# Gate products of an attention layer: 12 jobs of 512 columns in place of 24 jobs of 256

**Profiler page.** How to read it: one execution, slowest core, us unless ns; L and a number is a source line. 1 busy time by engine, 2 the same in 40 slices (tenths; PEclk the granted TensorE clock), 3 DMA queues, 4 the chain that set the end, 5 groups by cost and what they waited for, 6 DMA issues and landing times. The chain is left out here.

```text
span 1877.0 us, 22240 instructions
## 1 busy us (share of the span) xinstructions
PE 1684.2 (90%) x8995; PEld 1320.9 (70%) x8995; DVE 877.6 (47%) x1367; ACT 462.8 (25%) x779; POOL 36.8 (2%) x59
## 2 busy tenths in 40 slices
PE   4997989997799987989999899994998999799995
PEld 2555879456499976768786699963776877499972
DVE  0634975334355540028654555534007664555536
ACT  2102232111244421002320344411002221244420
POOL 0002010000000000000000000000000000000000
PEclk8987989665899997999999899996999999899997
DMA  9421110331345406331232455504432322445420
GB/s 360 155 90 45 46 46 2 108 117 46 134 146 196 150 0 220 129 135 50 85 135 90 179 182 194 197 8 148 158 135 70 111 90 90 179 177 182 182 87 22
DMA packets 102162, 228.80 MB, mean 122 GB/s; under 512 B 5441, under 2 KB 13761, under 8 KB 101313
## 3 DMA queue, kind: packets, MB, share of 16 engines
q1 hardware_dynamic: 99056, 219.80, 32.9%
q10 hardware_dynamic: 3024, 7.90, 1.1%
HBM read 226.64 MB, written 1.05 MB: 121 GB/s over the span
## 5 line engine op out<-in xcount | busy, mean ns | idle before, releaser
L814 PE MATMUL psum<-xT,ring 128*128 128x256 f32 (+1 forms) x1504 | 338.0, 386 | 10.4 <-issue 9.6
L814 PEld LDWEIGHTS psum<-xT,ring 128*128 128x128 f32 (+1 forms) x1504 | 274.1, 186 | 63.8 <-issue 15.2
L586 PE MATMUL psum<-channels_rounded,work_rounded 128*128 128x256 f32 x1536 | 284.6, 286 | 2.7 <-DVE work_rounded L654 2.7
L623 DVE TENSOR_TENSOR work_rounded<-ring,work_rounded 128x1024 fp32r<-128x1024 f32 x192 | 222.4, 1220 | 103.1 <-ACT work_rounded L614 102.9
L597 PE MATMUL psum<-work_rounded 128*128 128x512 f32 x1152 | 265.7, 390 | 0.0
L586 PEld LDWEIGHTS psum<-channels_rounded,work_rounded 128*128 128x128 f32 x1536 | 244.7, 195 | 5.0 <-issue 4.1
L597 PEld LDWEIGHTS psum<-work_rounded 128*128 128x128 f32 x1152 | 214.7, 188 | 43.6
L614 ACT ACTIVATE work_rounded<-ring 128x1024 fp32r<-128x1024 f32 x192 | 187.6, 1049 | 175.2 <-PE psum L597 108.3
L586 PE MATMUL psum<-work_rounded 128*128 128x256 f32 x768 | 219.3, 286 | 0.0
L586 PEld LDWEIGHTS psum<-work_rounded 128*128 128x128 f32 x768 | 149.4, 195 | 0.8
L1216 DVE RECIPROCAL work<-work 128x256 f32<-128x256 f32 x48 | 84.1, 1753 | 1.6
(11 more groups left out here) (353 smaller groups left out, 1966.8 us busy)
## 6 DMA issues: line engine op xcount, KB each, us to landing
ring<-in_w_in SPq DMA_DIRECT2D x22, 2048.0 KB, 8.1
ring<-in_w_ff SPq DMA_DIRECT2D x16, 2048.0 KB, 8.0
ring<-in_w_ff_in SPq DMA_DIRECT2D x16, 2048.0 KB, 7.7
ring<-in_w_ff_out SPq DMA_DIRECT2D x16, 2048.0 KB, 7.8
ring<-in_w_mod SPq DMA_DIRECT2D x12, 2048.0 KB, 8.0
ring<-in_w_out SPq DMA_DIRECT2D x6, 2048.0 KB, 8.0
ring<-in_w_up SPq DMA_DIRECT2D x4, 2048.0 KB, 9.0
ring<-in_w_ple_gate SPq DMA_DIRECT2D x4, 2048.0 KB, 8.0
```

The lines of the kernel that those rows point to most:

```text
L586: mm = pe.matmul(psum[:, 4 + 2 * half + q, i * SEQ:(i + 1) * SEQ], w1[pw][:, k, m * P:(m + 1) * P], y[py][:, k, :], start=((k, n) == (0, 0 ...
L623: dve.tensor_tensor(parts.low[i % 2][:, at], ring[:, SLOT * (n % RING) + 1024 * c: SLOT * (n % RING) + 1024 * (c + 1)], exact(parts.high[i ...
L814: mm = pe.matmul(ps[base:base + m, at:at + SEQ], unit[:, k, col:col + m], yT8[:, k, :], start=(k == 0), stop=(k == KC - 1))
```

**Timings so far.**

- median of 3 runs: 1878.1 us (1873.81 to 1878.79)
- the profiled execution, its own time: 1878.79 us
- its span in the profile: 1877.0 us
- TensorE (PE) busy: 1684.2 us, 90% of the span
- VectorE (DVE) busy: 877.6 us, 47%
- ScalarE (ACT) busy: 462.8 us, 25%
- mean granted TensorE clock: 0.913
- reciprocal of the gates, DVE, 128x256, 48 times: 84.1 us, mean 1753 ns

**Task.**

```python
def second_block(x, p, w_in, ...):
    for i in range(DEPTH_2):                      # 2 layers, x is 256 x 1024
        h = x @ w_in[i]
        (fq, fk, fv, ff_logit, sq, sk, sv, dq, dk, dv, iq, ik, iw, g) = split_cols(h)
        ...
        o_fox = fox_attention(fq, fk, fv, log_f)              # 6 heads
        o_sb = stick_breaking_attention(sq, sk, sv)           # 5 heads
        o_dsa = dsa_attention(dq, dk, dv, iq, ik, iw)         # 5 heads
        gates = jax.nn.sigmoid(g.reshape(b, s, N_BRANCH, D_MODEL))   # 3 x 1024 channels
        merged = (gates[:, :, 0] * (o_fox @ w_up_fox[i])
                  + gates[:, :, 1] * (o_sb @ w_up_sb[i])
                  + gates[:, :, 2] * (o_dsa @ w_up_dsa[i]))
        x = layer_norm(DEEPNORM_ALPHA * x + merged @ w_out[i], ln1_g[i], ln1_b[i])
        ...
```

**Modification.** A gate job now covers 256 of the gate channels in place of 128: two groups of 8 matmuls fill both halves of a PSUM bank (512 columns), one Exp empties them, and one add and one reciprocal over 512 columns follow. There are 12 such jobs; steps 0 to 11 hold one each, and steps 12 to 15 hold none. The order of the channels and the loads stay; a slot of the ring is free after two jobs in place of four.

```diff
-GATE_JOBS = 24
+GATE_JOBS = 12
 
 def attention_schedule():
...
-        first = 3 * n // 2
-        steps += [("gate", str(g)) for g in range(first + n % 2, min(first + n % 2 + 2 - n % 2, GATE_JOBS))]
+        if n < GATE_JOBS:
+            steps.append(("gate", str(n)))
         if last:
             steps.append(("V", last))
...
-                    last_use.update({f"g{u}": f"gate_{4 * u + 3}" for u in range(6)})
+                    last_use.update({f"g{u}": f"gate_{2 * u + 1}" for u in range(6)})
...
                             elif kind == "gate":
                                 n = int(name)
-                                w.done(channels(ps, 0, landed(f"g{n // 4}"), (n % 4) * P, P))
+                                u = landed(f"g{n // 2}")
+                                channels(ps, 0, u, 2 * (n % 2) * P, P)
+                                w.done(channels(ps, SEQ, u, (2 * (n % 2) + 1) * P, P))
...
-                                r.read(f"gate_{n}", act.activation(sig[:, SEQ * n:SEQ * (n + 1)],
-                                                                   r.open(f"gate_{n}", SEQ), ACT.Exp, scale=-1.0))
+                                r.read(f"gate_{n}", act.activation(sig[:, 512 * n:512 * (n + 1)],
+                                                                   r.open(f"gate_{n}"), ACT.Exp, scale=-1.0))
...
                             r.after(f"gate_{n}")
-                            g = sig[:, SEQ * n:SEQ * (n + 1)]
+                            g = sig[:, 512 * n:512 * (n + 1)]
                             do(dve.tensor_scalar(g, g, 1.0, None, ALU.add))
                             step(dve.reciprocal(g, g))
```

**Outcome.** New time over old: 1.0132, so slower.

| | before | after |
|---|---|---|
| median | 1875.95 us (1872.48 to 1878.79, 4 runs) | 1899.17 us (1897.86 to 1905.82, 4 runs) |
| ratio, with its 95% interval | | 1.0132 (1.01 to 1.0164) |
| span of the profiled execution | 1877.0 us | 1897.4 us |
| granted clock over the span | 0.913 | 0.903 |
| reciprocals of the gates on VectorE | 84.1 us | 80.5 us |

The kernel became slower by 23.2 us between the medians, and by 20.4 us between the two profiled spans.

What follows compares the result with a forecast made beforehand. TensorE, nearly always busy in the attention stage, was taken as the bound. Two layers of 9.4 lost waiting, less 3.0 gained, plus 1.5 for the clock, about 16 us on 1878.1, gave 1894 us, range 1885 to 1903.

Steps and rivals of the forecast that it cites:

- The gain in the stick-breaking steps: Attention stage, TensorE waiting for stick-breaking weights: waits of 2.00, 2.00 and 0.48 us become about 0.48 each, giving back about 3.0 us a layer.
- The waits of the bare steps: Steps 12 to 15, dsa heads without gate matmuls: TensorE stands 2.4 us before each V product, 9.4 us a layer.
- The last sigmoid: End of VectorE's work in the attention stage: now twice as long, it still fits ahead of the first up-product.
- The clock: TensorE's granted clock around the four gapped steps 12 to 15: running lower should cost about 1.5 us a layer.
- The sum: Whole kernel: two layers of 9.4 - 3.0 + 1.5, about 16 us, added to 1878.1 us.
- The way to the other side: Steps 12 to 15: waits of only 0.75 us each balance the gain; one clock dip fewer gives about 1875 us; faster 0.05.

**Why the prediction was right, and which term was too small.**

The change made the kernel slower, from 1875.95 to 1899.17 us, 1.0132 times the time before (95% interval 1.01 to 1.0164). The forecast was 1894 us, slower with a chance of 0.89, and its range of 1885 to 1903 us holds the measured median.

**The main cause.** The gate matmuls are what TensorE does while the other engines carry a head from its scores to its weights. The change moves them into steps 0 to 11 and leaves steps 12 to 15 with none (the bare steps), and there TensorE stands idle for 2.36, 2.03, 2.00 and 2.01 us in the first layer, and about as long in the second. Behind the first of these gaps its granted clock falls, to 0.52 over 20.7 us. With the new places alone, and the jobs as narrow as before, the kernel took 1.0153 times the time before; with the wide jobs but a gate job in every step it took 0.9965 times (0.9938 to 0.9992). So the places are the cause, and the wide job is not.

**The gain in the stick-breaking steps was forecast at 3.0 us a layer and was 3.4.** Before, two of these steps had one narrow gate job and a wait of 2.00 us for the weights; a third had two and waited 0.48 us, and the forecast put all three at 0.48 us. With a wide job in each the waits went from 4.48 to 1.11 us. They came out below 0.48 us each, 0.27 to 0.28 us, as VectorE's work on a wide job is shorter than on two narrow ones: one reciprocal over 512 columns took 3.35 us where two over 256 took 3.51, and one add 0.42 us where two took 0.56. The forecast overlooked a fourth such step. It showed no wait in the kernel before: the dip of the clock had stretched its gate matmuls to 7.91 us, against 7.07 us for as many at full clock, by more than such a wait is long. With two narrow jobs in every one of these steps, and no dip there, all four waited 0.47 or 0.48 us. From the kernel before:

```profile
934.50 7.91 PE L814 MATMUL psum<-xT,ring 128*128 128x256 f32 x32
942.39 0.41 PE L967 MATMUL psum<-work 128*128 128x64 f32 x2
```

At 0.48 us each, four steps would have given back 2.6 us, not 3.0; that the waits were shorter made up for it.

**The waits of the bare steps were forecast at 9.4 us a layer and were 8.4.** The reasoning held: ScalarE works in the fixed order of the steps, in which the Exps of head n stand ahead of the copy for head n-1, and those Exps wait for a maximum that VectorE has yet to find. The forecast took the end of that copy from a step of the kernel before in which gate work hid it, and the first bare step waited 2.36 us, just as worked out. The other three waited about 2.0 us, because on the slower clock the transpose itself ended later (it took 0.88 to 0.90 us in place of 0.55); the later steps grew all the same, from 4.54 to 5.92 us, as the scores took longer too. With the copy put ahead of the Exps in these steps the waits fell from 8.40 to 3.29 us, which shows the order as their cause. The last sigmoid fitted in as forecast: the first up-product waited 0.75 us for ScalarE's copy, as before.

**The clock was the term that was sized wrong.** It was put at about 1.5 us a layer, from a single dip to 0.87 over 13 us around the 2-us waits of the kernel before. By subtraction it cost 4.9 us more than before: the stretch from the forget-gate transposes to the first up-product grew by 9.89 us, and the waits account for 8.40 - 3.37 = 5.03 of that. A direct measure is near it: with useless matmuls put into the four gaps the granted clock stayed at 1.00 there, a bare step took 4.48 in place of 5.92 us, and the time from the first bare step's V product to the first up-product fell by 5.7 us in one layer and 5.6 us in the other; over the whole stretch 4.48 and 4.16 us of that remained. The fault was to take the length of a past dip as the price. That dip ended within a step with 7.91 us of unbroken gate matmuls; the bare steps have no such work, and the clock stayed low through the last three of them, the last V product and the transposes behind it. The Trainium skill says, in "TensorE: Matmul & The Clock Gate", section "A second HAM failure mode: psum-queue depth-cycling", that in a kernel which cycles through PSUM banks, frequent brief idle spells between groups of matmuls made the clock go back and forth between its two levels. The trace agrees in that gaps of about 2 us, and with the copy put ahead of the Exps even of 0.75 us, went with the low level, but here the clock did not go back and forth: it stayed down until the up-products.

**The sum.** Waits and clock came to 9.89 and 10.20 us in the two layers, against a forecast of 7.9 each. That the miss is no larger is in part luck: the clock cost 3.4 us a layer more than forecast, and the two errors on the waits, 1.0 us less lost and 0.4 us more gained, took 1.4 us off that. The profiled spans differ by 20.4 us, of which the two pipelines hold 20.1. The medians differ by 23.2 us; the remaining 3 us were not located, and the runs of the kernel before spread over 6 us by themselves.

**The way to the other side did not come.** It was that bare steps wait 0.75 us only, as the last V product does, and the clock keeps up. The last V product has no new head in front of it on ScalarE, so it was no model for them. Even when the copy was put first and the waits were brought to nearly that size (one of 1.04 and three of 0.75 us in the first layer), the kernel took 1.006 times the time before: the clock fell all the same, to 0.64 over 19.7 us, and the stretch to the first up-product took about 4.2 us a layer more than before, with no more waiting in all.

**What to carry to other kernels.**

Work that fills another chain's waits should be spread over all the steps that have such waits; where it must run short, ask first which steps have the shortest chain behind them, and what order the other engines keep there. A gap on TensorE is priced by its length and by the slower matmuls that follow it until the clock is back (here for 24 us, from 967.3 us to the first up-product); look in the profile at what comes after the gap, not only at how long it is. One wide job in place of two narrow ones is worth little by itself (here 0.16 us per reciprocal, 0.2 us of wait in a step, 1.5 to 1.7 us a layer), so the places that it forces on the schedule decide.

**What the runs showed of the hardware that was not expected.**

With one gap of 1.04 us and three of 0.75 us, and 2 to 4 us of small matmuls between them, the granted clock fell, to 0.64 over 19.7 us; with gaps of 2.00 to 2.36 us it was 0.52 over 20.7 us. Five matmuls of 128x256 in each gap, computing nothing, kept it at 1.00 there and made the kernel 6.7 us faster than the change alone. Whether it is the gaps themselves or the small matmuls between them that bring the clock down was not separated. Not every dip follows a gap in the records: in the kernel with a gate job in every step the clock was 0.66 from 855 to 860 us, and in the one with useless matmuls 0.66 from 860 to 865 us, with TensorE shown busy for all of the 5 us in both.

```profile
855.00:860.00 5.00, 5.00 (x16) 3.69 (x16) 4.76 (x17) 1.36 (x5) 0.00 (x0) 0.66 0.00 2
```
